# A transformer layer with experts: q, k, v in passes of 2, 4, 4 and 6 tiles

**Profile.** One profiled execution on the slowest core, in us unless ns is written; L12 is line 12 of the kernel. 1 busy time (PEld: TensorE's weight loads), 2 busy tenths in 40 slices (PEclk: granted clock), 3 DMA queues, 4 the chain that ended last, 5 costly groups with the idle time before them and its releaser, 6 DMA issues.

```text
span 1492.7 us, 14867 instructions
## 1 busy us (share of the span) xinstructions
PE 1341.8 (90%) x5779; PEld 676.5 (45%) x5779; DVE 680.3 (46%) x1043; ACT 144.1 (10%) x395; POOL 56.8 (4%) x67
## 2 busy tenths in 40 slices
PE   2899999988999889999998998999799899899896
PEld 2778778777888533323332322333223233233231
DVE  6737787595997722342332342332232233233135
ACT  2120000095000300000000000000000000000002
POOL 1000000012000000000000000000000000000000
PEclk9899999999999899999999999999999999999998
DMA  9999999922999878999999999999999999999993
GB/s 346 399 399 402 400 358 354 364 90 80 354 390 411 321 292 340 424 428 423 425 429 425 425 428 428 423 427 428 425 425 428 425 425 426 428 425 428 424 424 150
DMA packets 101051, 569.02 MB, mean 381 GB/s; under 512 B 5104, under 2 KB 23792, under 8 KB 67600
## 3 DMA queue, kind: packets, MB, share of 16 engines
q1 hardware_dynamic: 100480, 567.67, 93.4%
q0 software_dynamic: 528, 0.78, 0.3%
HBM read 566.27 MB, written 2.16 MB: 381 GB/s over the span
## 4 chain that ended last, share of the span: by engine, by line
PE 77%; DMA 12%; DVE 4%; issue 3%; ACT 2%; SPq 0%; DVEq 0%; ACTq 0%
PE PS L1450 25%; PE PS L1474 12%; DMA ring<-in_w_up 11%; PE PS L1248 11%; PE PS L1432 10%; PE PS L1357 6%; PE PS L1253 4%; PE PS L1340 2%; PE PS L1414 2%; DVE W L1132 1%; PE PS L1223 1%; DMA ring<-in_w_ada 1%; DVE W L830 1%; PE PS L1275 1%; PE PS L1295 0%
## 5 line engine op out<-in xcount | busy, mean ns | idle before, releaser
L1450 PE MATMUL PS<-ring,gysq 128*64 128x512 f32 x1024 | 239.0, 625 | 33.3 <-DMA ring<-in_w_up 29.5
L1474 PE MATMUL PS<-ring,W 128*64 128x512 f32 x1024 | 226.8, 595 | 13.2 <-ACT W L765 13.2
L830 DVE SCALAR_TENSOR_TENSOR W<-ring,sm,W 128x1024 f32<-128x1024 f32 x180 | 230.7, 1282 | 17.1 <-DMA ring<-in_w_ada 4.4
L1114 DVE TENSOR_SCALAR W<-W 128x256 f32<-128x256 f32 x32 | 25.7, 804 | 463.7 <-ACT W L761 463.7
L1450 PE MATMUL PS<-ring,W 128*64 128x512 f32 x1024 | 226.0, 599 | 1.1 <-DMA ring<-in_w_up 1.1
L1432 PE MATMUL PS<-W 128*128 128x512 f32 x256 | 143.3, 709 | 39.4 <-DVE W L1132 34.6
L1248 PE MATMUL PS<-r,ring 128*128 128x256 f32 x768 | 169.3, 383 | 1.7 <-ACT r L622 1.7
L1450 PEld LDWEIGHTS PS<-ring,gysq 128*64 128x64 f32 x1024 | 81.0, 144 | 189.9 <-issue 189.9
L1248 PEld LDWEIGHTS PS<-r,ring 128*128 128x128 f32 x768 | 147.6, 192 | 23.5 <-ACT r L622 1.8
L1450 PEld LDWEIGHTS PS<-ring,W 128*64 128x64 f32 x1024 | 72.8, 138 | 147.8 <-issue 145.4
L1474 PEld LDWEIGHTS PS<-ring,W 128*64 128x64 f32 x1024 | 74.2, 137 | 144.7 <-issue 137.6
(11 more groups left out here) (233 smaller groups left out, 774.0 us busy)
## 6 DMA issues: line engine op xcount, KB each, us to landing
ring<-in_w_gate SPq DMA_DIRECT2D x64, 2048.0 KB, 23.6
ring<-in_w_up SPq DMA_DIRECT2D x64, 2048.0 KB, 28.1
ring<-in_w_down SPq DMA_DIRECT2D x64, 2048.0 KB, 27.2
ring<-in_w_ada SPq DMA_DIRECT2D x32, 2048.0 KB, 14.5
ring<-in_w_qkv SPq DMA_DIRECT2D x17, 2048.0 KB, 14.1
ring<-in_w_ada SPq DMA_DIRECT2D x32, 1024.0 KB, 16.0
ring<-in_w_o SPq DMA_DIRECT2D x8, 2048.0 KB, 13.8
ring<-u_scr SPq DMA_DIRECT2D x2, 2048.0 KB, 13.5
```

The source lines that it names most:

```text
L830: ins = V.scalar_tensor_tensor(total, w, cT[:, t:t + 1], total, ALU.mult, ALU.add)
L1450: last = mm(PS[64 * j:64 * j + 64, i % 2, :].rearrange("p (m n) -> p m n", m=2), hE[i % 2][:, k], w[:, :, t, 256 * j:256 * j + 256], start ...
L1474: last = mm(PS[64 * q:64 * q + 64, bank + i2, :], hidT[:, b, 64 * j:64 * j + 64], w[:, b, 512 * ch:512 * ch + 512], start=(j + b == 0), st ...
```

**Old kernel.**

| what | value |
|---|---|
| time, median of 3 | 1494.49 us |
| profiled execution: its time, its span | 1494.89 us, 1492.7 us |
| TensorE matmul busy | 1341.8 us (90%) |
| VectorE busy | 680.3 us (46%) |
| ScalarE busy | 144.1 us (10%) |
| DMA mean over the span | 381 GB/s, 569.02 MB |
| GB/s in slices 8 and 9 of 0 to 39 (37.3 us each) | 90 and 80 |
| line 1253, matmul 128x512, 128 instructions | 55.9 us busy |
| line 830, a row of 128x1024, 180 instructions | 230.7 us busy, mean 1282 ns |
| granted TensorE clock, mean | 0.958 |

**Reference program.**

```python
mod = silu(c) @ w_ada + b_ada                      # 2048 x 12288
sh1, sc1, g1, sh2, sc2, g2 = split(mod, 6)
h = rmsnorm(x, norm1_g) * (1 + sc1) + sh1
q_a, k_a, v_a, q_b, k_b, v_b = split(h @ w_qkv)    # 1024, 128, 128, 1024, 1024, 1024 columns
y_a = sliding_window_attention(q_a, k_a, v_a, sinks, bias_a)   # 16 heads, 2 key/value heads
y_b = moba_attention(q_b, k_b, v_b, bias_b)                    # 16 heads, one block: causal
y = concat(rmsnorm(y_a), rmsnorm(y_b)) @ w_o
x = x + g1 * y
h = rmsnorm(x, norm2_g) * (1 + sc2) + sh2
x = x + g2 * experts(h)    # 4 groups x 8 experts, 2 per token, router on h, hidden width 512
return rmsnorm(x, final_g)
```

**Patch.** The four passes over the tiles of h have 2, 4, 4 and 6 tiles. Units of shift and scale are 2, 4, 4, 4 and 2 tiles; a unit of 2 tiles has rows of 512 columns, eight rows per chunk. The last pass takes the units 3 and 4 and two chunks per step. The key/value chunk is worked on ahead of the last pass in a bank of its own. `column_sums` becomes four matmuls with 32 columns of ones, each in its own group of 32 output partitions, and VectorE transposes blocks of 32x32 to put the sums into columns. The router's matmuls alternate between two halves of the output partitions. The first two heads' scores stand within the last pass, five transposes of x come after the last scores, three within the output projection, and the first norm of y stands ahead of the last heads' evacuation.

```diff
-QT = 4
+FIRST = [0, 2, 6, 10, 14, 16]
+QU = len(FIRST) - 1
+QN = 4
...
+ROWS = [(u, t) for u in (0, 1, 2, M0, 3, 4, M1, M2, M3, M4, M5, M6, M7) for t in range(KT)]
...
+def per_chunk(u):
+
+    return 8 if u < QU and tiles(u) == 2 else 4
...
-    rows(0, 0, 1, 2, 3)
...
+    rows(0, 0, 1)
+    qkv(0, 0)
+    rows(1, 0, 1)
+    qkv(0, 1)
+    rows(1, 2, 3)
+    qkv(1, 0)
+    rows(2, 0, 1)
+    qkv(1, 1)
+    rows(2, 2, 3)
+    qkv(1, 2)
+    rows(M0, 0, 1)
+    qkv(1, 3)
+    rows(M0, 2, 3)
+    qkv(2, 0)
+    rows(3, 0, 1)
+    qkv(2, 1)
+    rows(3, 2, 3)
+    qkv(2, 2)
+    rows(4, 0)
+    qkv(2, 3)
+    rows(4, 1)
+    qkv(QN + 1, 0)
     qkv(3, 0)
+    qkv(QN, 0)
...
             def shift_scale(q):
 
-                ts = slice(QT * q, QT * q + QT)
+                ts, n = slice(FIRST[q], FIRST[q + 1]), tiles(q)
                 dve.wait_ge(sum_ps, SUM_NO[q])
-                V.tensor_tensor(B1[:, ts], PS[:, 4, 384:384 + QT], bshT[:, ts], ALU.add)
-                V.tensor_tensor(A1[:, ts], PS[:, 4, 384 + QT:384 + 2 * QT], bscT[:, ts], ALU.add).then_inc(sum_ok, 1)
+                V.transpose(sums[0][:, 0:64 * n], PS[:, 4, 0:64 * n]).then_inc(sum_ok, 1)
                 dve.wait_ge(sum_ok, SUM_NO[q])
+                V.tensor_tensor(B1[:, ts], sums[0][:, 0:32 * n:32], bshT[:, ts], ALU.add)
+                link(V.tensor_tensor(A1[:, ts], sums[0][:, 32 * n:64 * n:32], bscT[:, ts], ALU.add))
                 V.tensor_tensor(A1[:, ts], A1[:, ts], g1T[:, ts], ALU.mult).then_inc(ab_ok, 1)
...
+            for _ in range(KT):
+                row()
+            shift_scale(1)
+            for q in range(1, QN):
+                dve.wait_ge(qkv_ok, QB * q)
+                for n in range(QB):
+                    add_part(q, n)
+                    if q == QN - 1 and n == QB - 1:
+                        logits(0)
+                    if q == 2 and n == 6:
+                        columns(0)
+                    if q == 2 and n == 8:
+                        shift_scale(3)
+                    for _ in range((2, 2, 2, 2, 2, 2, 2, 2, 4, 4, 4, 4, 0, 0, 0, 0)[n] if q == 2 else 2):
+                        row()
+                    if q == 1 and n == 12:
+                        shift_scale(2)
+                    if q == 2 and n == QB - 2:
+                        shift_scale(4)
+                    if q == QN - 1 and n == 14:
+                        columns(1)
+            logits(1)
+            columns(2)
...
             for h in range(NH + 6):
-                if h == NH:
+                if h == NH - 1:
...
+                if h == NH + 4:
+                    dve.wait_ge(yrt_ok, 1)
+                    link(V.reciprocal(rowsA, rowsA))
+                    for b in range(KT // 2):
+                        normal_y(b, rowsA, ynA_ok)
...
-                total, bank = acc_of[u in IN_LOW], 4 if u < QT else 5
-                for j in range(2 * QT):
-                    last = mm(PS[:, bank, 384 + j:384 + j + 1], total[:, j * P:(j + 1) * P], ones[:, 0:1], start=True, stop=True)
+                total, bank = acc_of[u in IN_LOW], 4 if u < QU else 5
+                m = 2 * tiles(u) if u < QU else 8
+                by_row = total[:, 0:m * P].rearrange("p (t r i) -> p r t i", t=m, r=4)
+                for r in range(4):
+                    last = mm(PS[32 * r:32 * r + 32, bank, 0:32 * m].rearrange("p (t i) -> p t i", t=m), ones[:, 0:32], by_row[:, r],
+                              start=True, stop=True)
                 last.then_inc(sum_ps, 1)
...
+                    if q == 3 and k == 0:
+                        pe.wait_ge(aff_act, KT // 2)
+                        pe.wait_ge(aff_dve, KT // 2)
+                        keys_values()
                     for b in range(4):
                         n = QB * q + 4 * k + b
                         if n >= 4:
                             pe.wait_ge(qkv_ok, n - 3)
+                        if q == 2 and k == 3 and b == 2:
+                            column_sums(4)
                         ps = PS[:, n % 4, :]
+                        parts = [(w4, t, FIRST[q] + t) for t in range(4 if q else 0)]
+                        if q in (0, QN - 1):
+                            parts += [(w2, t, (FIRST[QN] if q else 0) + t) for t in range(2)]
...
+                        if q == QN - 1 and k == 3 and b >= 2:
+                            scores(b - 2)
...
-                if h in X_AT:
-                    turn_x(X_AT.index(h))
...
+                if h >= NH + 1:
+                    turn_x(h - NH - 1)
...
-                return mm(PS[0:NR, 4, 0:T], wrA[:, n, :], x1T[:, n, :], start=(n == 0), stop=(n == KT - 1))
+                return mm(PS[HD * (n % 2):HD * (n % 2) + HD, 4, 0:T], wrA[:, n, :], x1T[:, n, :], start=(n < 2), stop=(n >= KT - 2))
...
-                    if half == 0 and b < 2:
-                        turn_x(len(X_AT) + b)
+                    if half == 0 and b == 0:
+                        for j in range(5, KT // 2):
+                            turn_x(j)
+                        pe.wait_ge(xT_ok, KT // 2)
...
+                if g == 3:
+                    for n in range(8, 14):
                         router_part(n)
...
-            for n in range(8, KT):
+            for n in range(14, KT):
                 last = router_part(n)
```

More of the change, by code:

```diff
@@ L110, with tiles @@
 HALVES = [(G1, 0), (G1, 1), (SC2, 0), (SC2, 1), (SH2, 0), (SH2, 1), (G2, 1), (G2, 0)]
[L111 to L114, removed]
+LAST = QU + len(HALVES) - 1
 def half_part(j):
[L119 to L127, removed]
-ROW_NO = {row: n + 1 for n, row in enumerate(ROWS)}
-SUMS = [0, 1, 2, half_part(0), 3, half_part(1), half_part(2), half_part(3), half_part(4), half_part(5)]
+    return QU + j
+M0, M1, M2, M3, M4, M5, M6, M7 = (half_part(j) for j in range(8))
+IN_LOW = {M0, M1, M3, M5, M7}
+BUFFER_BEFORE = {1: 0, 2: 1, 3: 2, 4: 3, M1: M0, M2: 4, M3: M1, M4: M2, M5: M3, M6: M4, M7: M5}
+ROWS = [(u, t) for u in (0, 1, 2, M0, 3, 4, M1, M2, M3, M4, M5, M6, M7) for t in range(KT)]
+ROW_NO = {row: n + 1 for n, row in enumerate(ROWS)}
+def tiles(u):
+    return FIRST[u + 1] - FIRST[u]
+def per_chunk(u):
+    return 8 if u < QU and tiles(u) == 2 else 4
+SUMS = [0, 1, 2, M0, 3, 4, M1, M2, M3, M4, M5]
 SUM_NO = {u: n + 1 for n, u in enumerate(SUMS)}
@@ L141, in rows @@
         for k in ks:
-            add("rows", (u, k), "rows", ROW_NO[u, 4 * k + 3])
+            add("rows", (u, k), "rows", ROW_NO[u, per_chunk(u) * (k + 1) - 1])
     def qkv(q, k):
-        add("qkv", (q, k), "qkv", 4 * (4 * q + k + 1) if q < QT else 4 * 4 * QT + 1)
+        if q == 0:
+            add("qkv", (q, k), "qkv", 8 * k + 8)
+        elif q < QN:
+            add("qkv", (q, k), "qkv", QB * q + 4 * k + 4)
+        elif q == QN:
+            add("qkv", (q, k), "qkv", QB * (QN - 1) + 8 * k + 8)
+        else:
+            add("qkv", (q, k), "kv", 1)
     def wo(g, half):
@@ L151, in wo @@
             add("wo", (g, half), "wo", 4 * g + (2 * half + 2 if g else 4))
-    rows(0, 0, 1, 2, 3)
[L154 to L165, removed]
+    rows(0, 0, 1)
[20 more added lines that the diff above has]
+    qkv(QN + 1, 0)
     qkv(3, 0)
-    rows(half_part(1), 2, 3)
+    qkv(QN, 0)
+    rows(M1, 0, 1)
     qkv(3, 1)
-    rows(half_part(2), 0)
+    rows(M1, 2, 3)
     qkv(3, 2)
-    rows(half_part(2), 1, 2)
+    qkv(QN, 1)
+    rows(M2, 0, 1)
     qkv(3, 3)
-    rows(half_part(2), 3)
-    qkv(QT, 0)
+    rows(M2, 2, 3)
     add("bias", 0, "bias", NHA)
@@ L186, in stream_plan @@
     for kind, i, s, who, value in order:
-        count[s] += 32 if kind == "rows" and i[0] < QT else 16
+        two = kind == "rows" and i[0] < QU or kind == "qkv" and i in ((0, 0), (QN, 0))
+        count[s] += 32 if two else 16
         number[kind, i] = (s, len(held.setdefault(s, [])) + 1, count[s])
@@ L257, in layer_kernel @@
         acc_of = [W[:, 6400:6400 + HALF], W[:, 5376:5376 + HALF]]
+        sums = [W[:, 4864:4864 + T], W[:, 1024:1024 + T]]
         rowsA, rowsB = W[:, 6400:6400 + T], W[:, 6400 + T:6400 + 2 * T]
@@ L436, in read_by @@
             def read_by(sp, who, value):
-                sp.wait_ge({"pe": pe_chunk, "qkv": qb_ps, "rows": rows_ok, "bias": lg_ok, "x": tx_ps, "wo": wo_ps}[who], value)
+                sp.wait_ge({"pe": pe_chunk, "qkv": qb_ps, "rows": rows_ok, "bias": lg_ok, "x": tx_ps, "wo": wo_ps, "kv": kv_ps}[who], value)
             def load(s, turn, dst, src):
@@ L470, in _ @@
                         expert_load(m)
-                if kind == "rows" and i[0] < QT:
-                    q, k = i
-                    rows4 = here.rearrange("p (t a n) -> p t a n", t=4, a=2)
+                if kind == "rows" and i[0] < QU:
+                    u, k = i
+                    m, n = per_chunk(u), tiles(u) * P
+                    rows4 = here.rearrange("p (t a n) -> p t a n", t=m, a=2)
                     for a in (SH1, SC1):
-                        n0 = a * D + q * QC
```

(117 more changed lines are left out.)

63 lines of the change are left out of this document (37 added, 26 removed).

**After the run.** New time over old: 0.9954, so close to no change.

The changed kernel takes 1488.48 us, the median of 5 runs (1487.29 to 1489.82); the kernel before takes 1495.39 us beside it (1494.01 to 1496.79). The ratio is 0.9954, 95% interval 0.9939 to 0.9968: faster by about 7 us, where 22 had been forecast. The profiled execution has a span of 1486.3 us, 6.4 less than before.

What follows compares the result with a forecast made beforehand. It took TensorE as what matters from 48 to 294 us, with DMA just as full. Gains of some 28 us, less 5 us for DMA, gave 1472 us, range 1463 to 1484.

Steps and rivals of the forecast that it cites:

- The start: Before the first pass: rows end near 35.5 us, 7 us sooner, and the first sum's new form gives 2.5 us.
- The sums: Between 48 and 294 us: four overlapping matmuls, about 0.5 us per sum against 1.68; some 5 us for five later sums.
- The deduction of 5 us against the stream: Second and third pass: chunks land 0 to 5 us before use, 1 KB pieces, second-pass sums may wait; 5 us off.
- The hand-over: From q, k, v to attention: key/value evacuation leaves the path and first logits come before the end; 3 us sooner.
- Attention: In the heads' loop: six transposes of x leave and the 1.67 us reciprocal runs ahead of the last heads; 4 us.
- The output projection and the router: After attention: three sums give 3.5 us, and the router, 3.57 us for eight parts, about 4 us.
- The experts: Last stage: bound by DMA, but their stream starts when TensorE frees the ring, so an earlier start moves the end.

**Why the gain was 7 us and not 22.**

The forecast was 1472 us, the measured time is 1488.48. **The main cause** is two waits of TensorE for VectorE in the passes. The first pass did begin 8.8 us sooner, as forecast, but the passes over q, k and v took 252.9 us where they had taken 246.5, although their sums became 4.6 us cheaper (six of 3.8 us together, after five of 8.4). By the trace of the changed kernel TensorE stood 3.83 us and 3.18 us before the sums of the last two units (groups of tiles that get their shift and scale together), for rows that VectorE finished 0.1 us before each of these sums, and after the first of these waits it ran at the lower clock: 16.3 us for 64 matmul instructions that take 13.9 at the full one, and 1.08 us for a sum of 0.57. That is 10 us.

Behind these waits lay another: once they were taken away (the kernel then took 1485.8 us), TensorE stood 4.16 us for two chunks of the last pass, in front of 14 us of key/value work that needs neither. With the two sums asked for one step later, VectorE's last two rows of the passes done ahead of the last step, and the key/value work put ahead of that wait, the kernel takes 1473.74 us, 14.7 less, with the same work and the same order of the weights in the stream. By its trace 7.7 us of these are in the passes, 2.7 on the way from them to head 2's logits, 1.9 between the last logits and the gather ahead of the experts (no run took this apart), and 2.5 behind the gather, where no edit reaches. So most of the missing time was in the order in which TensorE and VectorE wait for each other, not in the work and not in the bandwidth. The changed kernel's trace falls some 17 us short of the sum of the forecast's terms: near 7 in the start and the passes, 3.6 in the hand-over to attention, 3.4 in attention, 1.5 in the projection and 2.0 in the experts.

Point by point:

- *The start.* Forecast 9 us sooner: 7 from rows of half the width, 2.5 from the new form of the sum, less its transpose. Measured 8.8, but by other terms: the rows ended 5.6 us sooner (37.11 instead of 42.69), and the sum of half as many tiles took 0.46 us instead of 3.56. The new form had no part in it: with the former sums put back alone the first sum took 1.04 us and the first pass began at 39.26 us, at the same time. The total is right by two errors that cancel.
- *The sums.* Forecast 1.1 us each; measured 1.68 against 0.57, and with the former sums put back alone the kernel takes 1496.6 us instead of 1488.5. For the sums behind the first, right in mechanism and size: eight instructions of 256 columns in four column groups take 0.57 us, where a full-width instruction of that length takes 0.22, or 1.7 for eight. The Trainium skill, "TensorE: Matmul & The Clock Gate", section "Part 3: Packing small matmuls — row/col tiling", gives a measured speedup of 2.38 times for three column tiles of 32 at 512 columns. This trace, with 1.7 over 0.57 for four groups at 256 columns, agrees with it in kind, by 3.0 times.
- *The deduction of 5 us against the stream.* Against all the gains the forecast took off 5 us for chunks of weights that come late. This is the step that failed most. It looked for a wait for DMA in the second and third pass, and counted when chunks land. A wait for sums it allowed for in the second pass only, and there was none: its sum follows the first pass at once, at 63.18 us. Of that there was about 1 us: the chunk of the third pass landed at 156.2 us, 1.1 after TensorE wanted it, and with the three orders mended the waits for DMA come to 2.6 us in all. Only once VectorE's waits were gone did the stream cost more, the 4.16 us in front of the key/value work, and that went with the order of the waits. The count of VectorE's work against TensorE's steps was left out: VectorE is busy for 28.8 of 30 us between 105 and 135 us, where it had been for 17.5. Two rows and an addition take 3.2 us or more of a step of 3.46, in the steps of keys 4.1, and four half rows with such an addition 4.8. Where TensorE asks for a unit's sum exactly when its last rows are due, that surplus is a wait. What stood there in place of the 5 us for DMA were 10 us: 7.0 of waits for VectorE and 2.9 of low clock behind the first of them.
- *The hand-over.* Forecast 3 us sooner. The first logits do come 0.7 us after the last matmul instead of 3.1, but two of VectorE's rows stand between the first two heads' logits (3.25 us apart), and the third head is 0.6 us further from the end of the passes than before. With these rows moved ahead alone the two are 0.67 us apart, the third head comes 3.8 us behind the passes instead of 6.6, and the kernel takes 1483.9 us.
- *Attention.* Forecast 4 us from six transposes of x and a reciprocal of 1.67 us that leave the path, measured 0.6. The loop over the heads gained 1.6 us without the transposes of x, and 1.0 was lost behind it. The reciprocal did leave the place before the projection, but TensorE works in order, and the transposes of x now stand ahead of the last heads' products there. With them back in the loop the kernel takes 1485.2 us, no more than with them moved, and the reciprocal stands before the projection again.
- *The output projection and the router.* Forecast 7.5 us from three cheaper sums and the router's parts in two halves, measured 6.0. The parts of the router fell from 3.57 to 1.88 us for eight. Against that TensorE left the projection for 2.5 us after its first tile, for transposes of x and their evacuation. At the end VectorE is the bound: its last four rows end at 477.6 us and the gather's preparation waits for them.
- *The experts.* They start when TensorE frees the ring, as forecast: the 8.5 us that the gather was ahead reached their start nearly whole. From there 2 us were lost. The last four instructions in front of the first silu took 4.0 instead of 2.1 us, at a granted clock of 0.65 between 548.5 and 554.8 us; the same instructions before ran at 1.00. But this part takes from 988.4 to 991.6 us in the profiles of the changed kernel and of six that differ from it only ahead of this part, so the 2 us cannot be put down to the change. What brings the clock down there was not tried; it is open.

The Trainium skill, "PSUM — Partial Sum Buffer", section "Engine vs sequencer instructions", states that "MATMULs start and complete in program order". The run with the key/value work put ahead agrees: 14 us of ready matmuls had stood behind a wait of 4.16 us until they were written ahead of it, and then they began at once, at 186.21 us.

**What to carry to other kernels.**

When a stage is full on one engine and work is moved to start sooner, count the other engine's work per step as well as the DMA, and look for each place where the full engine asks for a result on the very step on which it is due; one step of slack took both such waits away here. Put every wait of an in-order engine behind all the work that does not need it. A wait that is taken away alone may gain little, because the next one was hidden behind it: here the sums a step later gave 2.7 us, with VectorE's rows moved as well 5.5, and with the key/value work ahead of its wait 14.7, of which 2.5 lie where no edit reaches. And when a forecast total comes true, check its terms one by one: the start came out right from two wrong ones.

**What the runs showed of the hardware.**

- A gap of 3.83 us in TensorE was followed by a stretch at the lower clock (granted 0.66 on average between 157 and 167 us) that cost another 3 us, nearly as much as the wait itself; so was the gap of 4.16 us (8.83 us for instructions of 6.91). The gap of 3.18 us in the changed kernel was not: the 16 instructions behind it took 7.06 us, as at the full clock. Yet in the kernel that differs only in where VectorE's last rows stand, much later, a gap of the same 3.18 us was followed by 9.59 us for the same 16 instructions (granted 0.72 between 185.2 and 195.5 us). The length of the gap alone does not decide it.
- VectorE's transpose of 32x32 blocks, 128x256 at fp32 out of PSUM, took 0.44 us, so the new form of the sums costs VectorE little.
- The first and last unit, in pieces of 1 KB, did not slow the stream down between 30 and 75 us: 394 to 397 GB/s against 394 to 399 before. From 167 to 177 us, with the last unit and the key/value chunk under way, it moved 351 GB/s against 403.
